# Second block, first layer: the order of queries and keys, convolution inputs, head norms and taps

### What does this kernel compute?

```python
h = _rmsnorm(x, norm_g[layer])
proj = jnp.einsum('bsd,de->bse', h, e_w_in[i])
u_val, u_gate, z_a, q_b, k_b, v_b, z_b = _split(proj, EVEN_SIZES)
y_a = _conformer_conv(u_val, u_gate, a_conv_w[i], a_conv_b[i], a_ln_g[i], a_ln_b[i]) * jax.nn.silu(z_a)
q = _rmsnorm(_split_heads(q_b, N_HEADS), b_qnorm_g[i])
k = _rmsnorm(_split_heads(k_b, N_HEADS), b_knorm_g[i])
v = _split_heads(v_b, N_HEADS)
y_b = _merge_heads(_moba_attention(q, k, v, slopes)) * jax.nn.silu(z_b)
y = jnp.concatenate([y_a, y_b], axis=-1)
...
def _conformer_conv(u_val, u_gate, w_dw, b_dw, ln_g, ln_b):
    h = u_val * jax.nn.sigmoid(u_gate)
    h = jnp.pad(h, ((0, 0), (CONV_WIDTH - 1, 0), (0, 0)))      # 31 taps
    y = lax.conv_general_dilated(h, w_dw[:, None, :], (1,), 'VALID', ...)
    y = _layernorm(y + b_dw, ln_g, ln_b)
    return jax.nn.silu(y)
```

### Which lines change?

Queries and keys (`eqk`) are computed first, without side work. The convolution's gate `eg` and value `eu` follow, with the head norms of keys and queries beside them at four steps a block. The taps then start with the values `ev`, go on beside `eza`, and what is left of them runs in one piece before `ezb`. The sigmoid of the gate, once one instruction for each of four blocks, becomes a copy for each block and one sigmoid over all four.

```diff
--- before.py
+++ after.py
@@ -56,7 +56,7 @@
 ckv_scaled ckv_hi ckv_lo dq_scaled dq_hi dq_lo rope_pe rope_done
 at_score at_neg at_exp at_p at_turn at_mix at_lo at_hi
 hb_scaled hb_hi hb_lo zpad conv_dve
-hn2_sq hn2_pe hn2_sqrt hn2_nr hn2_spread hn2_done
+hn2_sq hn2_pe hn2_sqrt hn2_nr hn2_spread hn2_done eg_sig
 sig z_silu y_hi y_lo ya ya_hi ya_lo
 hd_score hd_neg hd_exp hd_share hd_share_act hd_turn hd_mix hd_close
 cp_fl cp_pad cp_pos cp_pe cp_part cp_sig cp_hid cp_kc cp_kcd cp_vc cp_sc cp_sub cp_max cp_exp cp_p cp_turn
@@ -2514,10 +2514,10 @@
             pe_busy(e, 10)
             pe_spread(e, X_RMS[0], TC)
             pe_busy(e, 6)
-            pe_fm(e, "eg", w, 8, cols(512, 4), hb_hi, hb_lo, TC, ready=lambda k: e.wait_ge(s["hb_lo"], k + 1))
-            pe_fm(e, "eu", w, 8, C4, hb_hi, hb_lo, TC)
-            pe_fm(e, "eqk", w, 8, EQK, hb_hi, hb_lo, TC, beside=2)
+            pe_fm(e, "eqk", w, 8, EQK, hb_hi, hb_lo, TC, ready=lambda k: e.wait_ge(s["hb_lo"], k + 1))
             pe_side.queue += [pe_head_norm(e, "bk"), pe_head_norm(e, "bq")]
+            pe_fm(e, "eg", w, 8, cols(512, 4), hb_hi, hb_lo, TC, beside=4)
+            pe_fm(e, "eu", w, 8, C4, hb_hi, hb_lo, TC, beside=4)
             pe_tm(e, "ev", w, 8, EV, hb_hi, hb_lo, 2, beside=True)
             pe_fm(e, "eza", w, 8, cols(1024, 4), hb_hi, hb_lo, TC, beside=4)
             pe_side.queue.append(both(pe_heads(e, "b"), pe_conformer(e)))
@@ -2596,11 +2596,12 @@
             act_sqrt(e, X_RMS[0], TC)
             act_spread(e, X_RMS[0], TC, RSB[:, 0:TC])
             act_normed(e, 0)
-            act_fm(e, "eg", C4, lambda m, ps: empties(e.activation(SIG[:, m, :], ps[:, 0:TC], ACT.Sigmoid), ("eg", m)))
-            act_fm(e, "eu", C4, None)
-            act_fm(e, "eqk", EQK, lambda m, ps: copies(e, "eqk", lambda m: QB[:, m, :] if m < 4 else KB[:, m - 4, :])(m, ps[:, 0:TC]),
-                   beside=2)
+            act_fm(e, "eqk", EQK, lambda m, ps: copies(e, "eqk", lambda m: QB[:, m, :] if m < 4 else KB[:, m - 4, :])(m, ps[:, 0:TC]))
             act_side.queue += [act_head_norm2(e, "bk", KB, ("eqk", 7)), act_head_norm2(e, "bq", QB, ("eqk", 7))]
+            act_fm(e, "eg", C4, lambda m, ps: empties(e.activation(SIG[:, m, :], ps[:, 0:TC], ACT.Copy), ("eg", m)), beside=4)
+            wait_emptied(e, ("eg", 3))
+            e.activation(SIG[:], SIG[:], ACT.Sigmoid).then_inc(s["eg_sig"], 1)
+            act_fm(e, "eu", C4, None, beside=4)
             act_tm(e, "ev", EV, 2, lambda m, j, ps: empties(e.activation(VB[:, j, 256 * m:256 * m + 256], ps[:, 0:TC], ACT.Copy),
                                                            ("ev", m, j)), beside=True)
             act_fm(e, "eza", C4, lambda m, ps: act_gate(e, 0, "eza", m, ps), beside=4)
@@ -2651,17 +2652,17 @@
         def dve_second(e):
             dve_root(e, X_RMS[0], D, TC)
             dve_normed(e, 0)
-            dve_fm(e, "eg", C4, None)
+            dve_fm(e, "eqk", EQK, None)
+            dve_side.queue += [dve_head_norm2(e, "bk", KB, pc("b_knorm_g_2")), dve_head_norm2(e, "bq", QB, pc("b_qnorm_g_2"))]
+            dve_fm(e, "eg", C4, None, beside=4)
 
             def conv_in(m, ps):
                 if m == 0:
-                    wait_emptied(e, ("eg", 3))
+                    e.wait_ge(s["eg_sig"], 1)
                     e.wait_ge(s["zpad"], 1)
                 empties(e.tensor_tensor(CIN[:, m, 30:286], SIG[:, m, :], ps[:, 0:TC], ALU.mult), ("eu", m))
-            dve_fm(e, "eu", C4, conv_in)
+            dve_fm(e, "eu", C4, conv_in, beside=4)
             dve_side.along = dve_taps(e)
-            dve_fm(e, "eqk", EQK, None, beside=2)
-            dve_side.queue += [dve_head_norm2(e, "bk", KB, pc("b_knorm_g_2")), dve_head_norm2(e, "bq", QB, pc("b_qnorm_g_2"))]
             dve_tm(e, "ev", EV, 2, beside=True)
             dve_fm(e, "eza", C4, None, beside=4, after=lambda m: dve_gate(e, 0, "eza", m - 1) if m else None)
             dve_gate(e, 0, "eza", 3)
```

### Where does the old version spend its time?

The page is one execution under the profiler, slowest core; times in us unless marked ns, Lnnn a source line. Parts: engine busy times, 40 slices in busy tenths (PEclk is TensorE's granted clock), DMA queues, the critical chain, the costliest instruction groups (busy, mean ns, idle before and its releaser), DMA issues.

```text
span 2133.1 us, 29631 instructions
## 1 busy us (share of the span) xinstructions
PE 1982.6 (93%) x12343; PEld 1619.2 (76%) x12343; DVE 972.2 (46%) x1661; ACT 815.9 (38%) x1412; POOL 117.0 (5%) x221
## 2 busy tenths in 40 slices
PE   4999999999999788999999999999999995889898
PEld 2777799987776456878888887867999985678766
DVE  1315411132222575254444324544765469555564
ACT  1324322233222143144333213554654353555464
POOL 5210000000101110000000000000000000000000
PEclk7999999999999888999999999999999998889999
DMA  7665444444553111313333322222566643235311
GB/s 244 206 209 152 139 156 151 149 126 132 157 159 108 40 40 40 98 51 99 95 93 96 97 84 75 74 71 80 156 181 176 205 137 100 60 80 131 100 40 40
DMA packets 360357, 246.69 MB, mean 116 GB/s; under 512 B 28199, under 2 KB 344085, under 8 KB 360224
## 3 DMA queue, kind: packets, MB, share of 16 engines
q1 hardware_dynamic: 342288, 186.51, 30.4%
q0 software_dynamic: 17616, 58.09, 8.8%
q10 hardware_dynamic: 320, 0.20, 0.0%
HBM read 239.50 MB, written 5.24 MB: 115 GB/s over the span
## 4 chain that ended last, share of the span: by engine, by line
PE 82%; DVE 10%; ACT 5%; issue 2%; DMA 2%; POOL 0%; ACTq 0%; DVEq 0%; POOLq 0%
PE bank L430 19%; PE bank L432 18%; PE bank L431 18%; PE bank L493 3%; PE bank L494 3%; PE bank L495 3%; PE bank L613 2%; PE bank L1224 2%; DVE t L1942 2%; DVE t L392 1%; PE bank L1104 1%; DMA t<-in_ada_w 1%; ACT t L766 1%; DVE t L1997 1%; PE bank L1332 1%
## 5 line engine op out<-in xcount | busy, mean ns | idle before, releaser
L430 PE MATMUL bank<-t,t 128*128 128x512 f32 (+1 forms) x2308 | 812.4, 352 | 20.6 <-DVE t L392 6.7
L431 PE MATMUL bank<-t,t 128*128 128x512 f32 (+1 forms) x2308 | 786.9, 341 | 0.0
L432 PE MATMUL bank<-t,t 128*128 128x512 f32 (+1 forms) x2308 | 786.6, 341 | 0.0
L383 ACT ACTIVATE t<-t 128x1024 fp32r<-128x1024 f32 (+3 forms) x358 | 360.1, 1007 | 782.4 <-PE bank L432 573.6
L392 DVE TENSOR_TENSOR t<-t,t 128x1024 fp32r<-128x1024 f32 (+3 forms) x358 | 412.0, 1161 | 534.6 <-ACT t L383 534.3
L430 PEld LDWEIGHTS bank<-t,t 128*128 128x128 f32 x2308 | 441.5, 191 | 112.2 <-issue 51.2
L432 PEld LDWEIGHTS bank<-t,t 128*128 128x128 f32 x2308 | 441.7, 191 | 49.5
L431 PEld LDWEIGHTS bank<-t,t 128*128 128x128 f32 x2308 | 442.2, 192 | 48.3 <-issue 2.9
L493 PE MATMUL bank<-t,t 128*128 128x256 f32 (+1 forms) x608 | 177.7, 292 | 5.9 <-DVE t L841 4.0
L494 PE MATMUL bank<-t,t 128*128 128x256 f32 (+1 forms) x608 | 173.2, 285 | 0.0
L495 PE MATMUL bank<-t,t 128*128 128x256 f32 (+1 forms) x608 | 173.0, 285 | 0.0
(11 more groups left out here) (323 smaller groups left out, 1773.6 us busy)
## 6 DMA issues: line engine op xcount, KB each, us to landing
t<-in_ffn_w_in SPq DMA_DIRECT2D x88, 512.0 KB, 3.9
t<-in_ada_w POOLq DMA_DIRECT2D x80, 512.0 KB, 4.2
t<-in_m_w_v SPq DMA_DIRECT2D x32, 512.0 KB, 4.5
t<-in_m_w_qk SPq DMA_DIRECT2D x32, 512.0 KB, 4.8
t<-in_ffn_w_out SPq DMA_DIRECT2D x32, 512.0 KB, 4.1
t<-in_e_w_in SPq DMA_DIRECT2D x28, 512.0 KB, 3.8
t<-in_o_w_in SPq DMA_DIRECT2D x18, 512.0 KB, 3.8
t<-in_ada_w SPq DMA_DIRECT2D x16, 512.0 KB, 6.1
```

What stands on the lines that cost most here:

```text
L383: e.activation(whi[wts.part[n]][:, 0:m], raw[wts.slot[n]][:, 0:m], ACT.Copy).then_inc(s["w_hi"], 1)
L430: e.matmul(o, wh[:, k, :], hi(kk), start=kk == 0, stop=False, skip_group_check=True)
L431: e.matmul(o, wh[:, k, :], lo(kk), start=False, stop=False, skip_group_check=True)
L432: t = e.matmul(o, wl[:, k, :], hi(kk), start=False, stop=kk == K - 1, skip_group_check=True)
```

### What were the times without the change?

| | us |
|---|---|
| median of 3 executions | 2134.76 (2132.29 to 2135.2) |
| profiled execution's own time | 2134.82 |
| its span | 2133.1 |
| TensorE matmul busy | 1982.6 (93%) |
| VectorE busy | 972.2 (46%) |
| ScalarE busy | 815.9 (38%) |

### What happened to the run time?

The edit cost 0.8% of the run time.

| | before | after |
|---|---|---|
| median, us | 2134.98 (4 executions) | 2150.31 (4 executions, 2148.41 to 2154.44) |
| ratio to before, 95% interval | | 1.008 (1.0063 to 1.0096) |
| profiled execution, us | 2134.82 | 2148.41 |
| span, us | 2133.1 | 2146.7 |
| TensorE, VectorE, ScalarE busy, us | 1982.6, 972.2, 815.9 | 1986.0, 972.8, 811.7 |

The ratio is an estimate over all these executions; the two medians alone give 1.0072.

A forecast was written before the change was run, and what follows sets the result against it. The prediction took VectorE to bound the kernel while the taps run. A mean 5 us later plus 3 us of slow clock behind it gave 8 us more: 2142.8 us, range 2134 to 2152 us.

The forecast's parts named there:

- VectorE bounds this stage: Between activation conversion and first attention heads, VectorE was said to bind while taps run: always busy, TensorE 6.24 of 15 us.
- The work behind the last input: From the last convolution input, VectorE has 31 rounds (49 us), eight splits (9.1 us), four gates (1.3 us); taps end near 1839.5.
- seven rounds would run in one piece: Ahead of the conformer's mean, seven tap rounds fit nowhere else and run together, TensorE idle about 20 us.
- The time up to the last input: Eight blocks (23 us), head norms on TensorE (7.6 us) and waits (7 us) move the last input from 1742.46 to about 1780.
- Behind the mean: After TensorE's idle wait before the conformer's mean, the blocks behind it start slowly at a lower clock: another 3 us.
- VectorE does the head norms in time it had idle: Ahead of the taps, head norms use VectorE's idle time; this gain was called smaller than its added wait for inputs.

### Why the prediction had the direction right and the size wrong

Times here are counted from the layer's anchor, the matmuls that spread its first root. The main cause: the change makes VectorE's longest job, the convolution's 31 rounds of taps, start 45.3 us later in the layer (its last input comes 73.6 us after the anchor in place of 28.3), and behind that input VectorE still has 59.7 us of work with no gap, at the end of which TensorE has stood and waited for 18.6 us. The number that shows it is the comparison without taps: with 29 of the 31 taps left out, old and changed order took 2113.26 and 2114.84 us, and the conformer's mean, the first step that needs the taps' result, started 100.7 and 100.2 us after the anchor. With the taps it started at 120.3 and 133.4 us. The loss is there only while VectorE has the taps to do.

- **"VectorE bounds this stage."** Right. In the kernel before it was busy for 72.2 of the 72.6 us from the last convolution input to the end of the taps, in the changed one for all of the 59.65 us. The trick in reading it is that the stage is bound by VectorE only from its first tap on; before that, VectorE idled in both kernels.
- **The work behind the last input**, 49 us of taps, 9.1 us of splits and 1.3 us of gates, 59.4 us in sum. Right: it took 59.8 us to the start of the mean. The forecast that seven rounds would run in one piece with TensorE idle for about 20 us came out too (18.6 us).
- **The time up to the last input.** This is the step that failed, by size. I put eight blocks at 23 us, TensorE's part of the head norms at 7.6 us and the waits for them at 7 us, 37.6 us in all. It took 45.3 us, and the mean came 13.1 us later in place of 5.
  - The waits were 10.9 us (9.9 on the roots, 1.0 on the squares), 3.9 us more than forecast. The first three pairs took 5.7 us, near the forecast of 1.8 us a pair; the fourth took 5.2 us. It waited behind ScalarE's one sigmoid (1.06 us) and the two loads of its tables around it (1.28 us each), for which the forecast had no term.
  - The norms' own matmuls took 7.0 us, 0.6 less than forecast.
  - The clock, which I had left at full speed, was granted at 0.89 on the average of this stretch. What waits and norm matmuls leave is 27.4 us for eight blocks in place of 23, so 4.4 us more, and I put that down to the clock. The share is worked out from the rest and no run changes it alone, but two things bear it out. In windows of 3 us the clock was 0.80 and 0.64 from 1749 to 1755 and 0.64, 0.50 and 0.72 from 1767 to 1776, around the ends of two of the waits on roots (at 1749.76 and 1769.24). And with the head norms out of this stretch the same eight blocks ran at 1.00, 23.4 us in a window of 23.4.

  The three together are 7.7 us. That is what the forecast of 8 us (2142.8 us, range 2134 to 2152) missed: 7.3 us by the medians (15.3 us measured, 2150.31 against 2134.98), 8.0 us between the two traces. That the time fell inside the stated range says little, as the slowdown was nearly twice the forecast.
- **Behind the mean**, 3 us for a slow clock. About right in size: the way from the mean to the next layer's spread grew from 77.4 to 80.3 us. With TensorE kept busy so long that the mean ran at full speed, that way took 78.3 us, so about 2 us were the clock's. With the clock's 4.4 us ahead of the last input that makes some 6 of the 16 us, more than the 3 that the forecast gave it. But filling the wait wins nothing: with 65 steps of useless matmuls in it (130 by the trace), the kernel took 1.0099 of the time before (1.0083 to 1.0116) against 1.008 for the change without them.
- **"VectorE does the head norms in time it had idle."** True, and a trap. With the head norms put back beside the taps and the new order kept, the last input came 22.2 us earlier and VectorE's work behind it was only 10.8 us longer; the mean came 11.4 us earlier, and the kernel took 2139.74 us, ratio 1.0033 (1.0022 to 1.0044), in place of 1.008. A head norm crosses three engines in turn (a square on ScalarE, sums on TensorE, a root on ScalarE, a correction on VectorE, a spread on TensorE), and TensorE waits in program order for each. Beside the taps the kernel could better afford that, as TensorE had to wait for VectorE anyway; in front of the convolution's input every such wait delays the taps.
- **The order of the blocks** is what remains, 0.33%. Queries and keys in front of the input delay the taps by 23.1 us, and 21.4 of them are paid back at the mean. 19.4 us of that lay in the kernel before between the end of the taps (1815.0) and the mean (1834.4), as time for the last head norm and gate blocks, and vanish. VectorE's own work from the last input to the end of the taps gets only 2 us shorter (70.6 us after 72.6): six splits fewer stand in it, 8 in place of 14, but the fourth head norm and three more of the gates' products (L2240) move in.
- **The sigmoid** was no part of the forecast's sum. Its form didn't need to be: with one sigmoid a block again, and all else as changed, the ratio stayed at 1.008 (1.0058 to 1.0103). What was missing is the switch of tables between sigmoid and root, which both forms have in front of the last input: TensorE waited 11.2 us for the head norms with four sigmoids and 10.9 us with one. The switch can be seen, 1.28 us for a load, twice around the one sigmoid. The Trainium skill, page "ScalarE: Activation LUTs", section "What ACT_TABLE_LOAD costs", gives about 1283 ns for the load, with which the trace agrees, and another 1380 ns of draining; the traces here show the next activation right behind the load (load at 1765.53 for 1.28 us, the root at 1766.82), and so no such time.

What stays open: the changed kernel's last stretch, from the next layer's spread to the end, was 3 us longer in its trace than before (224.3 against 221.3 us), with a granted clock of 0.78 in a window of 15 us near the end where the kernel before had 1.00. The changed order doesn't always bring it about: with one sigmoid a block and all else as changed that stretch took 221.7 us, and with the head norms put back 221.5 us. In the two runs in which useless matmuls filled TensorE's wait ahead of the mean it took 224.6 and 224.5 us. What decides between the two lengths is not known. Of the 0.33% that the order alone costs, some 7 us by the medians, the trace shows 3.6 us up to the next layer.

The Trainium skill, page "Perfetto Trace Analysis", section "Optimization Strategies", advises to optimize the engines that block the critical path so that TensorE is kept going. This case agrees: with 46 us of VectorE's taps left out the mean came 19.7 us earlier in the old order and 33.2 us in the changed one. It adds a condition: taking work away from behind the moment at which the engine starts to block isn't enough, if that moment comes later by more (+45.3 us here, against -32.2 us behind it).

### What carries over to other kernels?

Where one engine has a long job that bounds a stage, the stage ends at that job's start plus everything queued behind it, so price a reordering by both terms: how much later the job can start, and how much less stands behind it. In this case small chains that cross several engines were cheaper beside the long job, where the others wait anyway, than in front of its input (22.2 us there against 10.8 behind). To find out whether a reordering acts through such a job, leave the job out of both orders: if they then take the same time, it does.

### What did the runs show of the hardware?

In this case TensorE's clock after a wait wasn't saved by filling most of the wait. With 15.85 us of matmuls and then 2.82 us without work, the eight matmuls behind took 2.98 us; with no gap they took 1.89 us, and after 18.56 us idle 3.75 us. In the run with the gap the granted clock was still 1.00 in the window of the gap (1845.00 to 1847.50), 0.81 in the next 1.5 us, in which the eight matmuls began, and 0.50 in the 2 us after: it fell when TensorE was already at work again. That the clock does rise under the filling shows in two windows of the run with 130 matmuls, which began at 1827.23: the granted clock was 0.55 in the window of the start and 1.00 in the next.

```profile
1825.00:1830.00 5.00, 5.00 (x28) 5.00 (x28) 5.00 (x12) 1.60 (x3) 0.00 (x0) 0.55 0.17 46
1830.00:1835.00 5.00, 5.00 (x48) 5.00 (x47) 5.00 (x14) 0.00 (x0) 0.00 (x0) 1.00 0.20 61
```
